# Each weight tile of the own-row projections multiplied as two 64-column halves in two column groups

## The chip, the cores and the metric

One Trainium2 chip. The program runs on all 8 of its cores at once; each core computes its share of the rows and nothing is exchanged between them. The metric is the device time in microseconds (us) of the slowest core. The median of three runs of the kernel before is 502.19 us (502.15 to 503.67).

## What is computed

One layer of a streaming encoder, on 512 prompt rows and 32 sample rows of width 1024, all in float32:

```python
h = rmsnorm(x)
c_q, c_kv, k_r, q_b, k_b, v_b, gate_a, gate_b = split(h @ w_in)
o_a = latent attention of (c_q, c_kv, k_r), block-causal     # branch A
o_b = attention over own chunk + 8 chunks before, with bias  # branch B
merged = sigmoid(gate_a) * (o_a @ w_a_proj) + sigmoid(gate_b) * (o_b @ w_b_proj)
x = x + merged @ w_out
# PEER: per row 8 heads x 16 experts out of 16384, by two product keys
q = rmsnorm(x) @ w_query                                     # 1024 -> 8 x 256
top-16 of the pair sums of q . sub_keys -> idx, g = softmax
x = x + sum_k g_k * gelu(h . expert_u[idx_k]) * expert_v[idx_k]
x = x + sigmoid(rmsnorm(x) @ w_ple_gate) * (p @ w_ple_proj)
y = rmsnorm(x)
```

## The kernel before

**Division.** A core owns 64 prompt rows and 4 sample rows, 68 together (`R`). Keys, values and latents of all 544 rows (`T`) are computed on every core; queries, gates, output projections and everything behind them only for the own 68 rows.

**The own-row projections.** They hold the weights stationary in tiles of 128 x 128 and stream the 68 own rows, transposed (128 features x 68), so that the result comes out with the features on the partitions. For output tile `m` and input tile `c` the multiply is `w[:, c, m*128:(m+1)*128]` by `rows[:, c, :]`, accumulated over `c` into 68 columns of a PSUM bank. These are: `cq` (24 multiplies), the four gate panels and `bq` (32 each; with `cq` 184 on the normed rows `hn`), the two `up` blocks (12 each on `cqT`), `a_proj` (32 on `oAT`), `b_proj` (32 on `oBT`), `out` (64 on `mergedT`), and `query0` to `query3` (32 each on `hfT`). The helper `columns_out` (L481) serves `cq`, the gates, `up`, `bq` and `a_proj`; `b_proj` (L737), `out` (L749) and `query_of` (L806) have loops of their own.

**Panels.** Weights come in panels of up to 2 MB through a ring of five slots. SyncE issues them in a fixed order written by hand (`PANELS`, `USED`), each when the panel before it in its slot has been used. `query0` takes the slot of `a_proj` and so waits for `a_out` 2, the end of the a projection; behind it in SyncE's queue stand the keys, `ple_proj`, `query1`, `query2` (waits for `b_out` 3), `query3` and `ple0` (wait for `out_out` 4).

**Order on TensorE.** It is the order of the code. In the front, own-row blocks alternate with `band_keys(0..7)` (L495, L497, L503: K for all rows, each value split in a high and a low part) and with small transposes. `band_values`, both attentions and their transposes follow. Then `a_proj`, `b_proj`, `out`, and PEER.

**PEER.** `schedule()` writes the steps of PEER: query0, scores of unit 0, norms (L789, L792), the repeated rows (L781), the routing of unit 0 on VectorE in 16 parts, meanwhile query1, scores of unit 1 and query2 on TensorE, then 68 picks. A pick gathers 128 expert rows of 8 KB (1 MB, POOL, L430, six buffers), takes a dot product per row on VectorE (L1559), a gelu on ScalarE, builds a diagonal of weights on VectorE (L1494), and adds the second halves of the rows by multiplies with that diagonal (L902). Buffers are freed by the pick's last multiply. query3 stands behind pick 6.

**Two column groups today.** L902 and L789 already write the two halves of a bank's partitions (0 to 63 and 64 to 127) with 64-column stationaries, one directly behind the other; so do the products of single heads, L131 on `oL` and on `bandV`, where a head has 4 or 8 trace entries before the next head takes the other half.

Of the kernel before, what the change touches and what calls it, by code (L numbers as in the profile page):

```python
# [24 lines left out]
P = 128  # L25
D = 1024
KD = D // P
# [5 lines left out]
R = CH + OS  # L33
OWN = SEQ - CH
QL, KVL, NOPE, ROPE = 384, 256, 64, 32
HEADS, PAIRS = 8, 4
# [98 lines left out]
def layer(nc, d):  # L135
    with ExitStack() as outer:
# [10 lines left out]
        ps = outer.enter_context(nc.psum_tensor("banks", [P, 8, 512], F32))  # L147
# [6 lines left out]
        hfT = sb(outer, "hfT", [P, KD, R])  # L154
# [4 lines left out]
        with ExitStack() as c:  # L159
# [41 lines left out]
            with ExitStack() as late:  # L201
# [6 lines left out]
                oBT = sb(late, "oBT", [P, PAIRS, R])  # L208
                mergedT = sb(late, "mergedT", [P, KD, R])
# [3 lines left out]
        with ExitStack() as c:  # L213
# [20 lines left out]
            at = sb(c, "at", [P, 2, TOPK], U32)  # L234
# [65 lines left out]
        B_AT = [(b, slice(j * R, (j + 1) * R)) for b, n in ((2, 4), (3, 2), (4, 2)) for j in range(n)]  # L300
        OUT_AT = [(b, slice(j * R, (j + 1) * R)) for b, n in ((6, 4), (7, 2), (0, 1), (1, 1)) for j in range(n)]
# [16 lines left out]
        with nc.Block("layer") as block:  # L318
# [115 lines left out]
            def _(pe):  # L434
# [8 lines left out]
                for c in range(KD):  # L443
                    pe.wait_ge(S("lat_high_ready"), c // 2 + 1)
                    pe.wait_ge(S("high_ready"), c + 1)
                    for t in range(TT - 1):
                        nc.tensor.matmul(ps[:, 2 + t, 0:LATU], h_high[:, c, t * P:(t + 1) * P], lat_high[:, c, :],  # L447
                                         start=c == 0, stop=False)
                    pe.wait_ge(S("low_ready"), c + 1)
                    for t in range(TT - 1):  # L450
                        nc.tensor.matmul(ps[:, 2 + t, 0:LATU], h_low[:, c, t * P:(t + 1) * P], lat_high[:, c, :],
                                         start=False, stop=False)
                    pe.wait_ge(S("lat_low_ready"), c // 2 + 1)
                    for t in range(TT - 1):
                        last = nc.tensor.matmul(ps[:, 2 + t, 0:LATU], h_high[:, c, t * P:(t + 1) * P], lat_low[:, c, :],
                                                start=False, stop=c == KD - 1)
# [4 lines left out]
                for c in range(KD):  # L461
                    for a in range(4):
                        last = nc.tensor.matmul(ps[32 * a:32 * a + SAMP, 6, 0:LATQ], h_tail[:, c, SEQ - OWN:T - OWN],
                                                latw[:, c, LATQ * a:LATQ * (a + 1)], start=c == 0, stop=c == KD - 1)
# [4 lines left out]
                for j, first, (t0, m) in [(i, 0, (i * P, P)) for i in range(TT - 1)] + [(TT - 1, 32 * a, (SEQ, SAMP)) for a in range(4)]:  # L469
                    last = nc.tensor.matmul(ps[first:first + m, 7, 300 + j:301 + j], square[:, 0, t0:t0 + m],  # L470
                                            const[:, C_ONES:C_ONES + 1], start=True, stop=True)
                last.then_inc(S("rcol_out"), 1)
                for i in (1, 0):
                    nc.tensor.matmul(ps[:, (0, 7)[i], 0:H2], const[:, C_ONES:C_ONES + P], square[:, 0, halves(i)],
                                     start=True, stop=True).then_inc(S("summed"), 1)

                def columns_out(bank, w, rows, n, first=0):

                    for m in range(n):
                        for c in range(rows.shape[1]):  # L480
                            last = nc.tensor.matmul(ps[:, bank, m * R:(m + 1) * R], w[:, c, first + m * P:first + (m + 1) * P],  # L481
                                                    rows[:, c, :], start=c == 0, stop=c == rows.shape[1] - 1)
                    return last

                def band_keys(i):
# [66 lines left out]
                for i in range(2):  # L552
                    for a in range(4):
                        last = nc.tensor.matmul(ps[32 * a:32 * a + ROPE, 6, i * R:(i + 1) * R], rope_q[:, ROPE * i:ROPE * (i + 1)],
                                                const[0:R, C_IDENT:C_IDENT + R], start=True, stop=True)
# [13 lines left out]
                for f in range(NC):  # L569
                    for j in range(PAIRS):  # L570
                        for hh in range(2):
                            r = slice(64 * hh, 64 * hh + 64)
                            last = nc.tensor.matmul(ps[:, (6, 7, 2, 3)[2 * f + hh], j * R:(j + 1) * R],
                                                    ukT[r, j, f * P:(f + 1) * P], qnT[r, j, :], start=True, stop=True)
# [13 lines left out]
                for f in range(NC):  # L588
                    for t in range(4):
                        last = turned(ps[:, 5 + f, t * P:(t + 1) * P], lat[:, t, f * P:(f + 1) * P], P)  # L590
# [66 lines left out]
                for b in range(KB):  # L657
                    n = min(P, MLAK - b * P)
# [75 lines left out]
                w = panel("b_proj", PAIRS, D)  # L734
                for m in range(KD):
                    for p in range(PAIRS):
                        last = nc.tensor.matmul(ps[:, *B_AT[m]], w[:, p, m * P:(m + 1) * P], oBT[:, p, :],  # L737
                                                start=p == 0, stop=p == PAIRS - 1)
                    if m in (3, 5, 7):
                        last.then_inc(S("b_out"), 1)  # L740

# [3 lines left out]
                for m in range(KD):  # L745
                    for c in range(KD):
                        if m == 0 and c in (0, 4, 6):
                            pe.wait_ge(S("merged"), 1 + max(0, c // 2 - 1))
                        last = nc.tensor.matmul(ps[:, *OUT_AT[m]], w[m // 4][:, c, (m % 4) * P:(m % 4 + 1) * P], mergedT[:, c, :],  # L749
                                                start=c == 0, stop=c == KD - 1)  # L750
                    if m in (3, 5, 6, 7):
                        last.then_inc(S("out_out"), 1)

# [42 lines left out]
                def query_of(j):  # L796

                    await_panel(f"query{j}")
                    w = panel(f"query{j}", KD, 512)
                    if j >= 2:  # L800
                        pe.wait_ge(S("qTS_in"), j - 1)
                    for m in range(4):
                        for c in range(KD):
                            if j == 0 and m == 0:
                                pe.wait_ge(S("hfT_in"), c + 1)
                            last = nc.tensor.matmul(ps[:, 2 + j % 2, m * R:(m + 1) * R], w[:, c, m * P:(m + 1) * P], hfT[:, c, :],  # L806
                                                    start=c == 0, stop=c == KD - 1)
                    last.then_inc(S("query_out"), 1)

                def scores(u):  # L810
# [920 lines left out]
```

## Time and profile before

| what | value |
| --- | --- |
| median of the runs | 502.19 us |
| the profiled execution, its own time | 503.0 us |
| its span (core 1, the slowest) | 501.2 us |
| spans of the eight cores | 489.6 to 501.2 us |
| TensorE multiplies busy, core 1 | 405.7 us, 81% |
| TensorE weight loads busy | 273.4 us |
| VectorE, ScalarE, POOL busy | 214.8, 116.7, 107.6 us |
| moved by DMA | 125.66 MB, 250 GB/s over the span |
| L481 on `hn` | 368 entries, 49.9 us |
| L806 (query0 to query3) | 256 entries, 48.5 us |
| L749 (out) | 128 entries, 14.5 us |

Times are microseconds from the start of the span. A float32 multiply of the code shows in the trace as two pairs of a weight load (PEld) and a multiply (PE), so 184 multiplies of `columns_out` on `hn` are 368 entries. Busy time is the union of the entries; the mean length of one entry (307 ns for L481) is its latency, since entries overlap. The granted clock is a share of 2.4 GHz.

### The profile page before, as it was taken

What the parts mean: (1) busy time and instruction counts of PE and PEld (TensorE: products, weight loads), DVE (VectorE), ACT (ScalarE), POOL (GpSimd) and SP (SyncE); (2) the same over time, 40 slices, a digit from 0 to 9 for tenths busy, and PEclk for the clock granted to TensorE, in tenths of its full rate; (3) what the DMA queues carried; (4) which work ended last, traced back from release to release, by engine and by line L of the source; (5) the groups of instructions that cost most, each with busy time, mean ns of one, the idle gap of its engine ahead of it and who ended that gap; (6) DMA issues with size and microseconds to landing.
All of it is one profiled execution on the core that took longest, in us unless ns stands there. A gap on an engine that the chain in (4) does not pass through costs nothing.

```text
span 501.2 us, 6104 instructions; the slowest of 8 cores (489.6 to 501.2 us)
## 1 busy us (share of the span) xinstructions
PE 405.7 (81%) x2437; PEld 273.4 (55%) x2437; DVE 214.8 (43%) x574; ACT 116.7 (23%) x247; POOL 107.6 (21%) x92
## 2 busy tenths in 40 slices
PE   0999999999999898999999596675666667667474
PEld 0999999998585436999997292041110001112022
DVE  1953011001410624111643763677777644464642
ACT  2881001114211323001210401311311200041544
POOL 2430000004000000001131503244444444335200
PEclk9988888888888898999655957588655555969788
DMA  7999445938402809499896974999999999999910
GB/s 200 340 322 346 159 169 169 294 140 278 147 0 65 282 1 282 145 299 352 308 299 210 299 288 162 320 335 344 337 343 341 341 327 337 340 324 347 378 39 21
DMA packets 18268, 125.66 MB, mean 251 GB/s; under 512 B 3680, under 2 KB 5284, under 8 KB 6448
## 3 DMA queue, kind: packets, MB, share of 16 engines
q0 software_dynamic: 9792, 71.31, 41.5%
q1 hardware_dynamic: 8448, 53.97, 32.9%
q8 instruction: 19, 0.31, 0.2%
q14 instruction: 9, 0.07, 0.0%
HBM read 124.63 MB, written 0.88 MB: 250 GB/s over the span
## 4 chain that ended last, share of the span: by engine, by line
PE 61%; DMA 25%; issue 5%; DVE 5%; ACT 2%; POOL 1%; SPq 0%; ACTq 0%; DVEq 0%; POOLq 0%
DMA expert_rows<-in_uv,idx 22%; PE banks L481 12%; PE banks L806 10%; PE banks L131 6%; PE banks L902 5%; PE banks L749 3%; DMA expert_rows<-in_uv,idxS 2%; PE banks L495 2%; PE banks L497 2%; PE banks L503 2%; PE banks L517 2%; PE banks L612 2%; PE banks L525 2%; PE banks L519 2%; DVE expert_rows L1559 1%
## 5 line engine op out<-in xcount | busy, mean ns | idle before, releaser
L902 PE MATMUL banks<-expert_rows,diag 128*64 128x512 f32 x256 | 102.6, 909 | 68.0 <-DVE diag L1494 67.8
L430 POOL DMA_INDIRECT expert_rows<-in_uv,idx x64 | 80.6, 1259 | 144.5 <-PE banks L902 116.7
L1559 DVE SCALAR_TENSOR_TENSOR expert_rows<-expert_rows,hf_rep 128x1024 f32<-128x1024 f32 x64 | 78.3, 1224 | 66.5 <-DMA expert_rows<-in_uv,idx 66.1
L902 PEld LDWEIGHTS banks<-expert_rows,diag 128*64 128x64 f32 x256 | 17.9, 183 | 144.4 <-DVE diag L1494 137.4
L1149 ACT ACTIVATE act<-pre,small 128x1 f32<-128x1 f32 x68 | 19.7, 294 | 143.7 <-DVE expert_rows L1559 143.5
L481 PE MATMUL banks<-hn,ring 128*128 128x68 f32 x368 | 49.9, 307 | 0.0
L481 PEld LDWEIGHTS banks<-hn,ring 128*128 128x128 f32 x368 | 49.6, 223 | 0.2 <-issue 0.2
L806 PEld LDWEIGHTS banks<-hfT,ring 128*128 128x128 f32 x256 | 47.8, 294 | 1.5 <-issue 1.5
L806 PE MATMUL banks<-hfT,ring 128*128 128x68 f32 x256 | 48.5, 382 | 0.0
L412 POOL TENSOR_TENSOR ring_low<-ring,w_high 128x2048 fp32r<-128x2048 f32 x2 | 10.0, 4993 | 90.6 <-ACT w_high L1037 82.1
L1494 DVE TENSOR_SCALAR diag<-const,act,g 128x64 f32<-128x64 f32 x64 | 19.8, 310 | 16.1 <-ACT act L1149 16.0
L447 PE MATMUL banks<-lat_high,h_high 128*128 128x288 f32 x32 | 6.9, 348 | 11.7 <-ACT lat_high L970 11.7
L1223 DVE TENSOR_TENSOR bandK<-banks,rstd 128x272 f32<-128x272 f32 x8 | 3.5, 442 | 29.5 <-PE banks L503 29.4
L420 POOL MEMSET qTS<- 128x576 f32 x1 | 0.6, 582 | 70.9 <-DVE hfT L1401 70.9
L749 PE MATMUL banks<-mergedT,ring 128*128 128x68 f32 x128 | 14.5, 275 | 0.0
L749 PEld LDWEIGHTS banks<-mergedT,ring 128*128 128x128 f32 x128 | 14.4, 192 | 0.0
L447 PEld LDWEIGHTS banks<-lat_high,h_high 128*128 128x128 f32 x32 | 5.8, 236 | 11.7 <-ACT lat_high L970 11.7
L1203 DVE SCALAR_TENSOR_TENSOR h_low<-ring,gain,h_high 128x544 fp32r<-128x544 f32 x8 | 6.4, 799 | 11.9 <-ACT h_high L967 11.9
L1308 DVE TENSOR_REDUCE small<-banks 32x1 f32<-32x1056 f32 x1 | 1.2, 1246 | 23.6 <-PE banks L131 23.6
L495 PE MATMUL banks<-h_high,w_high 128*128 128x272 f32 x64 | 11.2, 324 | 0.0
L1013 ACT ACTIVATE gateT<-banks 128x272 f32<-128x272 f32 x4 | 1.6, 398 | 40.1 <-PE banks L481 40.1
L1149 ACT ACT_TABLE_LOAD x8 | 10.3, 1283 | 0.1
(287 smaller groups left out, 587.9 us busy)
## 6 DMA issues: line engine op xcount, KB each, us to landing
ring<-in_gate SPq DMA_DIRECT2D x4, 2048.0 KB, 15.7
ring<-in_query SPq DMA_DIRECT2D x4, 2048.0 KB, 20.9
ring<-in_out SPq DMA_DIRECT2D x2, 2048.0 KB, 11.0
ring<-in_xT SPq DMA_DIRECT2D x4, 544.0 KB, 8.5
ring<-in_bk SPq DMA_DIRECT2D x1, 2048.0 KB, 16.7
ring<-in_up SPq DMA_DIRECT2D x1, 2048.0 KB, 19.2
ring<-in_bq SPq DMA_DIRECT2D x1, 2048.0 KB, 11.1
ring<-in_bv SPq DMA_DIRECT2D x1, 2048.0 KB, 14.4
```

What stands on the lines that cost most here:

```text
L131: last = nc.tensor.matmul(out, lhs, rhs, start=j == 0, stop=j == n - 1)
L430: nc.gpsimd.indirect_dma_start(buf[:, i % BUFS, :], None, d["uv"], bass.IndirectOffsetOnAxis(which, 0)).then_inc(S(f"expert_in{i % BUFS}") ...
L447: nc.tensor.matmul(ps[:, 2 + t, 0:LATU], h_high[:, c, t * P:(t + 1) * P], lat_high[:, c, :], start=c == 0, stop=False)
L481: last = nc.tensor.matmul(ps[:, bank, m * R:(m + 1) * R], w[:, c, first + m * P:first + (m + 1) * P], rows[:, c, :], start=c == 0, stop=c ...
L495: nc.tensor.matmul(out, w_high[:, c, f], h_high[:, c, t], start=c == 0, stop=False)
L497: nc.tensor.matmul(out, w_high[:, c, f], h_low[:, c, t], start=False, stop=False)
L749: last = nc.tensor.matmul(ps[:, *OUT_AT[m]], w[m // 4][:, c, (m % 4) * P:(m % 4 + 1) * P], mergedT[:, c, :], start=c == 0, stop=c == KD - 1)
L806: last = nc.tensor.matmul(ps[:, 2 + j % 2, m * R:(m + 1) * R], w[:, c, m * P:(m + 1) * P], hfT[:, c, :], start=c == 0, stop=c == KD - 1)
L902: last = nc.tensor.matmul(ps[64 * n:64 * n + 64, 0, :], diag[:, i % 4, :], vector, start=False, stop=i == len(items) - 1)
L1149: nc.scalar.activation(act_[:, i % 4:i % 4 + 1], pre[:, i % 4:i % 4 + 1], ACT.Gelu, scale=norm_of(j)).then_inc(S("activated"), 1)
L1494: tensor_scalar(diag[:, i % 4, 0:pairs.shape[1]], pairs, act_[:, i % 4:i % 4 + 1], weight, ALU.mult, ALU.mult).then_inc(S("diag_ready"), 1)
L1559: nc.vector.scalar_tensor_tensor(row, row, 1.0, (repS if step[1] == SAMPLE_UNIT else rep)[:, :], ALU.mult, ALU.mult, accum_out=pre[:, i % ...
```

## The change

The helper `two_tiles` replaces one multiply by two: columns 0 to 63 of the weight tile are held stationary and written to partitions 0 to 63 of the same PSUM columns, columns 64 to 127 to partitions 64 to 127. Both stream the same rows and have the same start and stop flags. The second one carries the semaphore where there was one. All own-row projections go through it; nothing else changes.

```diff
+                def two_tiles(bank, at, w, col, rows, start, stop):
+
+                    for n in range(2):
+                        last = nc.tensor.matmul(ps[64 * n:64 * n + 64, bank, at], w[:, col + 64 * n:col + 64 * n + 64], rows,
+                                                start=start, stop=stop)
+                    return last
+
                 def columns_out(bank, w, rows, n, first=0):
 
                     for m in range(n):
                         for c in range(rows.shape[1]):
-                            last = nc.tensor.matmul(ps[:, bank, m * R:(m + 1) * R], w[:, c, first + m * P:first + (m + 1) * P],
-                                                    rows[:, c, :], start=c == 0, stop=c == rows.shape[1] - 1)
+                            last = two_tiles(bank, slice(m * R, (m + 1) * R), w[:, c, :], first + m * P, rows[:, c, :],
+                                             c == 0, c == rows.shape[1] - 1)
                     return last
...
-                        last = nc.tensor.matmul(ps[:, *B_AT[m]], w[:, p, m * P:(m + 1) * P], oBT[:, p, :],
-                                                start=p == 0, stop=p == PAIRS - 1)
+                        last = two_tiles(*B_AT[m], w[:, p, :], m * P, oBT[:, p, :], p == 0, p == PAIRS - 1)
...
-                        last = nc.tensor.matmul(ps[:, *OUT_AT[m]], w[m // 4][:, c, (m % 4) * P:(m % 4 + 1) * P], mergedT[:, c, :],
-                                                start=c == 0, stop=c == KD - 1)
+                        last = two_tiles(*OUT_AT[m], w[m // 4][:, c, :], (m % 4) * P, mergedT[:, c, :], c == 0, c == KD - 1)
...
-                            last = nc.tensor.matmul(ps[:, 2 + j % 2, m * R:(m + 1) * R], w[:, c, m * P:(m + 1) * P], hfT[:, c, :],
-                                                    start=c == 0, stop=c == KD - 1)
+                            last = two_tiles(2 + j % 2, slice(m * R, (m + 1) * R), w[:, c, :], m * P, hfT[:, c, :],
+                                             c == 0, c == KD - 1)
```

The order of the work stays, and SyncE's instructions are the same. On TensorE each row of own-row multiplies has twice the count at half the width. In the front, before (name of the result, its sources, rows x columns of the result, and how many in a row):

```order
L503 MATMUL banks<-h_high,ring_low 128x272 x8
L481 MATMUL banks<-hn,ring 128x68 x32
L481 MATMUL banks<-cqT,ring 128x68 x24
L495 MATMUL banks<-h_high,w_high 128x272 x8
L497 MATMUL banks<-h_low,w_high 128x272 x8
```

and with the change:

```order
L510 MATMUL banks<-h_high,ring_low 128x272 x8
L480 MATMUL banks<-hn,ring 64x68 x64
L480 MATMUL banks<-cqT,ring 64x68 x48
L502 MATMUL banks<-h_high,w_high 128x272 x8
L504 MATMUL banks<-h_low,w_high 128x272 x8
```

The block of gate0 and the two up blocks keep their place between two band-key blocks, 56 multiplies becoming 112 half multiplies. On TensorE from the a projection to query1, before:

```order
L481 MATMUL banks<-oAT,ring 128x68 x16
L440 MATMUL banks<-const,oS 128x128 x4
L481 MATMUL banks<-oAT,ring 128x68 x16
L737 MATMUL banks<-oBT,ring 128x68 x32
L749 MATMUL banks<-mergedT,ring 128x68 x64
L806 MATMUL banks<-hfT,ring 128x68 x32
L768 MATMUL banks<-const,xT_own 64x128 x8
L822 MATMUL banks<-keys,qT 64x128 x4
L789 MATMUL banks<-const,x_square 64x1 x16
```

and with the change:

```order
L480 MATMUL banks<-oAT,ring 64x68 x32
L440 MATMUL banks<-const,oS 128x128 x4
L480 MATMUL banks<-oAT,ring 64x68 x32
L480 MATMUL banks<-oBT,ring 64x68 x64
L480 MATMUL banks<-mergedT,ring 64x68 x128
L480 MATMUL banks<-hfT,ring 64x68 x64
L773 MATMUL banks<-const,xT_own 64x128 x8
L827 MATMUL banks<-keys,qT 64x128 x4
L794 MATMUL banks<-const,x_square 64x1 x16
```

Here too only count and width moved; all of them are now issued by line 480 of the helper.

## Rows read from the trace of the kernel before

**Rows 1.** Spans of three cores and their mean granted clock

```profile
core 1: 501.2 us, clock 0.769
core 5: 500.9 us, clock 0.762
core 6: 490.5 us, clock 0.781
```

**Rows 2.** The chain that ended last, core 1: shares by engine

```profile
PE 61%; DMA 25%; issue 5%; DVE 5%; ACT 2%; POOL 1%; SPq 0%; ACTq 0%; DVEq 0%; POOLq 0%
```

**Rows 3.** The chain in order of time, core 1: start us, us, what

```profile
38.03 6.34 PE banks L481 x48
44.37 1.18 PE banks L495 x8
...
48.94 1.33 PE banks L495 x8
...
52.50 14.87 PE banks L481 x112
...
258.11 13.87 PE banks L806 x64
...
328.17 4.58 PE banks L131 x32
```

**Rows 4.** The same chain over 186 to 243 us

```profile
190.56 2.11 PE banks L131 x32
...
195.03 2.66 PE banks L131 x64
...
199.66 3.72 PE banks L481 x32
...
203.81 3.52 PE banks L481 x32
...
214.49 14.29 PE banks L749 x128
228.78 7.15 PE banks L806 x64
...
237.38 0.93 PE banks L789 x30
238.31 1.88 PE banks L792 x16
```

**Rows 5.** Stretches, core 1: us, engines busy (x), PEclk, DMA share, GB/s

```profile
52.50:67.40 14.90, 14.90 (x113) 14.90 (x113) 0.44 (x1) 0.79 (x2) 0.00 (x0) 0.81 0.54 176
...
190.60:192.70 2.10, 2.10 (x33) 1.97 (x34) 1.00 (x2) 0.00 (x0) 0.00 (x0) 0.50 1.06 187
203.80:207.30 3.50, 3.50 (x35) 3.50 (x33) 0.50 (x3) 0.00 (x0) 0.00 (x0) 1.00 0.02 5
...
211.00:250.00 39.00, 39.00 (x363) 38.57 (x361) 13.61 (x60) 4.59 (x10) 2.83 (x4) 0.89 0.97 323
...
262.00:275.50 13.50, 13.50 (x57) 10.71 (x58) 4.65 (x15) 1.12 (x5) 1.35 (x1) 0.50 0.65 222
...
296.00:309.40 13.40, 12.46 (x48) 7.50 (x47) 5.02 (x17) 1.12 (x5) 4.01 (x4) 0.62 0.28 94
309.40:479.00 169.60, 105.94 (x364) 24.39 (x364) 104.82 (x273) 37.95 (x84) 66.88 (x51) 0.68 0.98 336
```

**Rows 6.** A stretch of core 6

```profile
252.00:468.00 216.00, 143.67 (x577) 46.62 (x576) 136.21 (x374) 48.92 (x111) 82.91 (x68) 0.69 0.97 332
```

**Rows 7.** A stretch of core 5

```profile
290.00:310.00 20.00, 18.87 (x76) 13.59 (x75) 7.96 (x30) 1.12 (x5) 4.30 (x6) 0.57 0.41 152
```

**Rows 8.** SyncE's issues in order of time, core 1: start us, us, what

```profile
207.37 0.33 SPq L330 DMA_DIRECT2D ring<-in_query  x1
```

**Rows 9.** Groups of TensorE entries by shape: out<-in, stationary, moving, xcount | busy us, mean ns

```profile
L131 PE MATMUL banks<-oL,ring 128*64 128x68 f32 x32 | 2.1, 324 | 1.7 <-DVE oL L1364 1.7
L792 PE MATMUL banks<-x_square,const 128*128 128x4 f32 x16 | 1.9, 254 | 0.0
...
L789 PE MATMUL banks<-const,x_square 128*64 128x1 f32 x32 | 1.1, 195 | 0.0
```

## The prediction

> **What bounds the kernel now.** Read in this order: the spans of the cores, the chain of waits, its pieces in order of time, the stretches with clock and DMA rate, and SyncE's issues.
>
> The spans [rows 1] tell which core to follow: cores 1 and 5 end last, core 6 ends 10.7 us before core 1. The shares of the chain [rows 2] give 61% to TensorE and 25% to DMA, but that is an average over two halves with different limits. In order of time the chain stays on TensorE, multiply after multiply, to 272 us [rows 3, 4], and TensorE never waits for a weight panel. The front, to the a projection at 199.66 us, is TensorE-bound; the own-row blocks alone take 48 and 112 entries in 6.34 and 14.87 us [rows 3]. An entry is one row of the trace; each float32 multiply of the code makes two, so the 208 own-row multiplies of the front (24 + 128 + 32 on hn, 24 on cqT) are 416 entries.
>
> From 211 us it is different. SyncE issues query0's panel at 207.37 us, when the second a block is done [rows 8], and from there the DMA engines run at 323 and 336 GB/s with two dips: 222 GB/s over 262 to 275.5 us and 94 GB/s over 296 to 309.4 us [rows 5]. Core 6 moves its gathers at 332 GB/s over 216 us without such a dip [rows 6], and that is its 10.7 us. So the rear, 211 to 479 us, is bound by bytes, and TensorE counts there only where its blocks hold up the six gather buffers.
>
> **The change, part by part.** 464 multiplies with a 128-column stationary become 928 with 64 columns. Semaphores, panels, waits and all other engines stay; the streamed elements per column group stay. What changes is the time of one old entry, now a pair of half entries in two column groups.
>
> *What an entry costs now.* With 68 moving columns 132.6 ns in the front (21.21 us / 160, clock 0.81) [rows 3, 5], 112 ns at full clock, 2.4 GHz (7.15 us / 64) [rows 4], and 217 ns at 1.2 GHz (13.87 us / 64) [rows 3]. With four moving columns it still costs 117 ns (1.88 us / 16) [rows 4, 9]. So the moving columns do not set it: the load of 128 columns does.
>
> *What a pair costs.* Three kinds of row of this kernel already work in two column groups. L789, 64-column stationary, one moving column: 30 entries, 15 pairs, in 0.93 us, 62 ns a pair [rows 4, 9]. The oL block, 64-column stationary and 68 moving columns, the very shape of the change: 16 pairs in 2.11 us at clock 0.50, 132 ns [rows 4, 5, 9], where the 128-wide entry takes 217 ns. The bandV block, whose heads change column group only every eight entries: 32 pairs in 2.66 us, 83 ns at full clock [rows 4]. In the new code the two halves stand directly behind each other, as in L789, so I take 62 ns at full clock, 76 ns at clock 0.81 (62 / 0.8125) and 132 ns at 1.2 GHz. The bounds at 0.81 are 66 ns (exactly half) and 102 ns (83 / 0.8125, as badly paired as bandV).
>
> *Changes of width.* Some 13 block edges to the first query block now go between 128 and 64 columns. The row: eight entries of L495 behind a narrow block take 1.33 us, behind an own-row block 1.18 us [rows 3], so an edge costs 0.15 us at most, 2 us in all. The 62 ns hold two such edges for 15 pairs, so long blocks should come out nearer 71 ns at 0.81; that 5 ns on 416 pairs, 2.1 us, is the allowance, and nothing is added. The Trainium skill (TensorEngine Tiling (Array Packing), Key Properties) says that changing the tiling mode drains TensorE, which speaks against this change; if that drain came on top of the 76 ns, the time would be 2 us longer.
>
> *Front.* 416 x (132.6 - 76) = 23.5 us off the path (27.7 and 12.7 us at the bounds). All of it shows, since what else is in the front hangs on TensorE. *a projection.* 64 entries in 3.72 + 3.52 us become 64 x 62 ns: 3.3 us less (3.7 and 1.9 at the bounds). Both lie before query0's issue, which so moves from 207.4 to 180.6 us: **26.8 us**.
>
> *b, out, query0.* 256 entries x (112 - 62) = 12.8 us. I cost these at nothing. The cover is the DMA stream behind query0's issue, whose start they do not move; they bring the gathers' indices earlier, into a stream that is already full. If the stream had room, up to 12.8 us more would show.
>
> *query1 to query3.* 192 entries. On core 1 they run at clock 0.50 and make the dips: TensorE is late for the first picks, and query3 stands between picks. At 335 GB/s the dips are worth 13.5 x (1 - 222/335) + 13.4 x (1 - 94/335) = 4.6 + 9.6 = 14.2 us. With blocks of 8.4 us (64 x 132 ns) or 4 us (at full clock) in place of 13.9 the first dip goes and about a third of the second stays: 11 us. Core 5 has one dip, 152 GB/s over 20 us, worth 10.9 us, of which I take 8 [rows 7].
>
> *What is late next.* The panels. query0's own panel would land some 9.5 us after its issue, and the out block would end 11 us after it; query1 and query2 should be waited for by one or two us each. That is inside the DMA stream and costs nothing more.
>
> **Sum.** Core 1: 501.2 - 26.8 - 11 = 463.4 us; core 5: 500.9 - 26.8 - 8 = 466.1 us. Which core gets the low clock changes from run to run; I take 464 us as the slowest span. The profiled execution took 503.0 us, 1.8 more than its span, and the median of the runs is 0.8 lower, so 1 us is added: **465 us**.
>
> **The rivals.**
>
> *A, the halves pair badly* (12 in 100). The reordering that pairs L789 might fail on blocks with new weights every multiply. Price as bandV: 12.7 + 1.9 us, and 8 us of dips: 478.6 + 1, say 480 us. For it: the bandV row. Against it: the oL row.
>
> *B, slower: the halves go one after the other* (6 in 100). Column groups would then only double the instructions. The nearest row is the block of 32-column stationaries in one group: 143 ns an entry with 128 moving columns (4.58 us / 32) [rows 3], so a lone half with 68 columns costs about 76 ns, a pair 152 ns. Then 416 x 19 ns = 8 us in the front, 2.6 us in the a block, and some 4 us of deeper dips: 517 us. It decides from a pair cost of 133 ns in the front. Lower bound no loss, upper bound 266 ns (a half as dear as a whole), far above. Against it: the L789 and oL rows, where pairs overlap. The Trainium skill (TensorEngine Tiling (Array Packing), Instruction Overhead) advises against taking the tiling factor from a dimension that is already small, as a multiply has a floor of about 60 cycles; the one-column pairs at 62 ns show no such doubling here.
>
> *C, every saved TensorE nanosecond shows* (3 in 100). 23.5 + 3.3 + 12.8 + 192 x (217 - 132) = 56 us, 446 us. Against it: 84.3 MB follow query0's issue (39 us x 323 GB/s of panels and 216 us x 332 GB/s of gathers [rows 5, 6]). At 336 GB/s they need 251 us from 184 us on, 3.6 us behind the issue as now, then the 22 us of end that core 1 has behind 479 us: 457 us at the earliest.
>
> *D, something in the front holds up the shorter TensorE chain* (3 in 100): a panel such as gate1, or the doubled instruction stream. Half of the front's gain lost: 478 us. Against it: over 52.5 to 67.4 us the DMA engines move 176 GB/s [rows 5], half of what they can, so panels have slack.
>
> **Numbers.** The forecast has 76 in 100, its own range 457 to 473 us. With A it holds 88; 455 to 480 us leaves out B, part of C and the tails. Faster by more than 0.3% (about 1.5 us, what a measurement here can tell) 0.93, within 0.3% 0.01, slower 0.06.
>
> **What would show it.** Own-row blocks of the front at 70 to 80 ns a pair, 64 pairs in 4.5 to 5 us instead of 8.5; the a block starting near 176 us on core 1 and query0's issue near 180.6; DMA above 320 GB/s from there to the last gather near 441 us, without a stretch under 200 GB/s. The chain should leave TensorE some 30 us before query3. I am wrong on the pairing if half entries of one group start over 100 ns apart in the front; wrong on the bound of the rear if gathers end much later than 257 us after query0's first bytes, or if DMA shows dips and the time is still lower.

## The result and the profile after

The change takes 467.16 us (median of four runs, 465.74 to 468.54), the kernel before 502.17 us in the same series: ratio 0.9344, 95% interval 0.9128 to 0.956. On another chip, with six runs, it took 468.98 us against 503.54, ratio 0.9322 (0.9296 to 0.9347). On a third, where TensorE's front ran at full clock, both kernels were shorter: 455.34 against 480.94 us, ratio 0.9509 (0.9432 to 0.9586). Medians are of all runs; ratios and intervals leave out runs in which one half of the chip's cores was held at a lower clock and took longer.

The forecast was 465 us. The profiled execution took 468.54 us; its slowest core is now core 5. Three cores of it, to compare with [rows 1]:

```profile
core 1: 443.3 us, clock 0.804
...
core 5: 466.7 us, clock 0.764
core 6: 455.0 us, clock 0.775
```

In the shares of its chain, against [rows 2], TensorE fell from 61 to 51% and DMA rose from 25 to 30%. The "issue" share, time in which an engine waited for nothing that the profile shows, rose from 5 to 9%: that is new, and stands in no term of the forecast's sum (its rival D names a doubled instruction stream, for the front alone).

```profile
PE 51%; DMA 30%; issue 9%; DVE 6%; ACT 2%; POOL 1%; SPq 0%; ACTq 0%; DVEq 0%
```

The chain in order of time in the front, core 5 (start us, us, what), against [rows 3]:

```profile
36.74 3.51 PE banks L480 x96
40.24 1.33 PE banks L502 x8
...
48.54 7.28 PE banks L480 x204
55.81 1.46 issue
57.27 0.93 PE banks L480 x19
...
61.77 4.62 PE banks L480 x128
...
82.50 4.20 PE banks L480 x115
86.70 1.46 issue
88.15 0.65 PE banks L480 x13
```

96 half entries, which are 48 pairs, take 3.51 us where 48 whole entries took 6.34: 73 ns a pair. The longer blocks give 72 ns (4.62 us / 64). But two blocks are torn in the middle by 1.46 us of "issue" each. The same view from the a projection to the first gather, against [rows 4]:

```profile
179.41 2.15 PE banks L480 x64
...
182.14 6.67 PE banks L480 x216
...
189.33 4.10 issue
193.44 6.84 PE banks L480 x64
...
201.00 4.00 PE banks L480 x127
205.01 2.20 issue
207.21 3.00 PE banks L480 x89
...
211.75 2.96 issue
...
227.68 1.16 POOL expert_rows L430
```

Here the holes take 2.2 to 4.1 us. Between 201.00 and 205.01 us the pairs run at 63 ns (4.00 us / 64); then nothing is issued. Stretches of the same core (us, engines busy (x), PEclk, DMA share, GB/s), against [rows 5, 7]:

```profile
189.33:193.44 4.11, 0.01 (x3) 0.01 (x2) 0.00 (x0) 0.00 (x0) 0.00 (x0) 0.89 0.93 327
...
193.44:200.27 6.83, 6.83 (x128) 6.69 (x128) 0.88 (x4) 0.00 (x0) 0.00 (x0) 0.56 0.96 267
...
184.20:227.70 43.50, 33.01 (x764) 32.18 (x762) 14.18 (x61) 5.15 (x13) 1.58 (x3) 0.84 0.91 304
...
280.00:310.00 30.00, 20.32 (x80) 7.18 (x80) 21.67 (x67) 6.66 (x16) 11.83 (x10) 0.73 0.99 343
310.00:444.00 134.00, 85.83 (x284) 17.33 (x280) 79.87 (x202) 29.73 (x66) 50.53 (x40) 0.64 0.98 336
```

In the first row TensorE has nothing (0.01 us busy in 4.11) while the DMA engines are full. The 6.83 us after it are 64 pairs (128 entries, of which the chain counts 64) mostly at 1.2 GHz (granted clock 0.56), 107 ns each. The last two rows show that the dip of core 5 [rows 7] is gone: 343 GB/s over 280 to 310 us.

**Where the 34.2 us of core 5 went.** All pairs of numbers here are core 5 before and core 5 after. query0's panel is issued at 210.8 and at 184.2 us: 26.6 us earlier. From there to the last gather's landing it is 266.7 us before (477.5) and 259.7 after (443.9): 7.0 us. From the last gather to the end 23.4 and 22.8 us. The sum, 26.6 + 7.0 + 0.6, is the difference of the spans, 500.9 - 466.7.

### The profile page after: what moved, and what is told of

It reads as the page before. It is cut to its first block, busy times and chain, and to the rows that moved or that the text cites. A ratio compares the mean times of both kernels' runs of the same rounds, so it can differ in the third digit from the quotient of the medians.

```text
span 466.7 us, 7960 instructions; the slowest of 8 cores (443.3 to 466.7 us)
## 1 busy us (share of the span) xinstructions
PE 349.2 (75%) x3365; PEld 209.8 (45%) x3365; DVE 215.5 (46%) x574; ACT 117.0 (25%) x247; POOL 105.1 (23%) x92
## 4 chain that ended last, share of the span: by engine, by line
PE 51%; DMA 30%; issue 9%; DVE 6%; ACT 2%; POOL 1%; SPq 0%; ACTq 0%; DVEq 0%
DMA expert_rows<-in_uv,idx 26%; PE banks L480 11%; PE banks L131 7%; PE banks L907 5%; DMA expert_rows<-in_uv,idxS 3%; PE banks L502 2%; PE banks L504 2%; PE banks L510 2%; PE banks L619 2%; PE banks L524 2%; PE banks L526 2%; PE banks L532 2%; PE banks L931 2%; PE banks L440 2%; DMA ring<-in_latent 1%
## 5 line engine op out<-in xcount | busy, mean ns | idle before, releaser
L907 PE MATMUL banks<-expert_rows,diag 128*64 128x512 f32 x256 | 104.2, 914 | 79.3 <-DVE diag L1499 79.1
L430 POOL DMA_INDIRECT expert_rows<-in_uv,idx x64 | 78.0, 1218 | 138.8 <-PE banks L907 108.0
L1154 ACT ACTIVATE act<-pre,small 128x1 f32<-128x1 f32 x68 | 19.8, 294 | 158.2 <-DVE expert_rows L1564 158.2
L480 PE MATMUL banks<-hn,ring 128*64 128x68 f32 x736 | 27.3, 244 | 1.5 <-issue 1.5
L480 PEld LDWEIGHTS banks<-hn,ring 128*64 128x64 f32 x736 | 26.2, 156 | 2.7 <-issue 2.7
L1499 DVE TENSOR_SCALAR diag<-const,act,g 128x64 f32<-128x64 f32 x64 | 19.8, 310 | 3.3 <-ACT act L1154 3.2
L480 PE MATMUL banks<-hfT,ring 128*64 128x68 f32 x512 | 18.2, 236 | 2.4 <-issue 2.4
L480 PEld LDWEIGHTS banks<-hfT,ring 128*64 128x64 f32 x512 | 18.0, 150 | 3.9 <-issue 3.9
L480 PE MATMUL banks<-mergedT,ring 128*64 128x68 f32 x256 | 11.4, 264 | 4.8 <-issue 4.8
L447 PE MATMUL banks<-lat_high,h_high 128*128 128x288 f32 x32 | 6.8, 345 | 10.2 <-ACT lat_high L975 10.2
L480 PEld LDWEIGHTS banks<-mergedT,ring 128*64 128x64 f32 x256 | 10.9, 175 | 5.3 <-issue 5.1
L1313 DVE TENSOR_REDUCE small<-banks 32x1 f32<-32x1056 f32 x1 | 1.2, 1245 | 23.6 <-PE banks L131 23.6
L502 PE MATMUL banks<-h_high,w_high 128*128 128x272 f32 x64 | 11.2, 325 | 0.0
L447 PEld LDWEIGHTS banks<-lat_high,h_high 128*128 128x128 f32 x32 | 5.8, 234 | 10.2 <-ACT lat_high L975 10.2
L504 PE MATMUL banks<-h_low,w_high 128*128 128x272 f32 x64 | 10.3, 310 | 0.0
## 6 DMA issues: line engine op xcount, KB each, us to landing
ring<-in_up SPq DMA_DIRECT2D x1, 2048.0 KB, 19.8
```

The source lines that it names most:

```text
L430: nc.gpsimd.indirect_dma_start(buf[:, i % BUFS, :], None, d["uv"], bass.IndirectOffsetOnAxis(which, 0)).then_inc(S(f"expert_in{i % BUFS}") ...
L480: last = nc.tensor.matmul(ps[64 * n:64 * n + 64, bank, at], w[:, col + 64 * n:col + 64 * n + 64], rows, start=start, stop=stop)
L502: nc.tensor.matmul(out, w_high[:, c, f], h_high[:, c, t], start=c == 0, stop=False)
L504: nc.tensor.matmul(out, w_high[:, c, f], h_low[:, c, t], start=False, stop=False)
L907: last = nc.tensor.matmul(ps[64 * n:64 * n + 64, 0, :], diag[:, i % 4, :], vector, start=False, stop=i == len(items) - 1)
L1154: nc.scalar.activation(act_[:, i % 4:i % 4 + 1], pre[:, i % 4:i % 4 + 1], ACT.Gelu, scale=norm_of(j)).then_inc(S("activated"), 1)
```

## The experiments

The leading theory, number 1 in the quotes: pairing shortens the front, the rear is bound by the bytes behind query0's issue, and the dips are the only other thing to win. Its rivals came from the prediction and, later, from the new "issue" holes. Twelve runs were made on three chips; ratios are against the kernel before on the same chip. On the chips of experiments 1 to 8 the front ran at full clock, so their times are compared with a before of 483.18 us (1 to 4) and 480.94 us (5 to 8).

### 1. Halves only in the front

```diff
-                        last = two_tiles(*B_AT[m], w[:, p, :], m * P, oBT[:, p, :], p == 0, p == PAIRS - 1)
+                        last = nc.tensor.matmul(ps[:, *B_AT[m]], w[:, p, m * P:(m + 1) * P], oBT[:, p, :],
+                                                start=p == 0, stop=p == PAIRS - 1)
```

and likewise in `out` and `query_of`.

> Halves only in cq, the gates, up, bq and the a projection; b_proj, out and query0 to query3 whole as before. Theory 1 (behind query0's issue the time is set by the bytes that follow it): query0 is issued when it is with the change, near 184 us on the slow cores, the dips of the DMA rate around query1 to query3 come back in part, 467 to 477 us, most likely 471. Theory 2 (every nanosecond of TensorE on its chain shows): 256 entries x 54 ns and 192 x 85 ns come back, less the 10 us of gaps that the changed kernel shows in its last blocks, about 487 us.

467.21 us, ratio 0.9671 (0.9627 to 0.9715). The expectation had reckoned with a front at clock 0.81, so its 467 us met this number by chance: query0 is issued at 169.9 us and not near 184. The dip comes back, on core 3 while query3 runs at 1.2 GHz (second row):

```profile
217.00:255.00 38.00, 28.78 (x126) 17.43 (x126) 26.36 (x87) 7.44 (x18) 10.00 (x9) 0.63 0.99 334
255.00:270.00 15.00, 14.88 (x58) 9.67 (x57) 4.32 (x13) 1.12 (x5) 3.41 (x4) 0.57 0.20 69
270.00:300.00 30.00, 16.95 (x64) 6.34 (x64) 18.70 (x56) 5.81 (x14) 12.38 (x10) 0.72 1.00 327
```

From query0's issue to the last gather (439.1) it takes 269 us on this core; 15 us at 69 GB/s instead of 335 are worth 15 x (1 - 69/335) = 11.9 us.

### 2. Whole tiles in b, out and query0 only

> Halves everywhere but in b_proj, out and query0. Theory 1 (gaps from late instruction blocks): with half the instructions in this stretch the gaps of 1 to 4 us in it vanish, and the stretch from the end of the a projection to the end of query0 takes as long as with halves, 28 to 30 us; the time is 467 us within 2. Theory 2 (gaps have another cause, such as a late panel or merged sums): the gaps stay, the stretch takes 28.6 + 10 us, and the time rises by some 4 us or more.

456.3 us, ratio 0.9459 (0.9412 to 0.9505): by the ratios 10.2 us less than experiment 1 ((0.9671 - 0.9459) x 483.18), and only the halves of query1 to query3 differ. In b, out and query0 there is no hole, and from the end of the a projection to the end of query0 it takes 28.7 us, as theory 1 had it. On core 4, its slowest, query0's issue is at 170.6 us and the last gather lands at 429.6, 259 us later. The three blocks without halves cost nothing that the end shows.

### 3. Halves only in the rear

```diff
-                            last = two_tiles(bank, slice(m * R, (m + 1) * R), w[:, c, :], first + m * P, rows[:, c, :],
-                                             c == 0, c == rows.shape[1] - 1)
+                            last = nc.tensor.matmul(ps[:, bank, m * R:(m + 1) * R], w[:, c, first + m * P:first + (m + 1) * P],
+                                                    rows[:, c, :], start=c == 0, stop=c == rows.shape[1] - 1)
```

> The opposite: cq, the gates, up, bq and the a projection whole, halves in b_proj, out and the queries. Theory 1 (bytes behind query0's issue): query0 is issued at 207 to 210 us as before, only the dips of the DMA rate get smaller, 492 to 498 us. Theory 2 (every nanosecond of TensorE shows): 256 x 54 ns and 192 x 85 ns less 10 us of gaps, about 482 us.

469.45 us, ratio 0.9722 (0.9671 to 0.9773), so 13.7 us less than before where the expectation had 4 to 10. The halves of the rear are worth nearly as much as those of the front on a chip with a full clock. On core 6, the slowest, the last gather lands 258 us after query0's issue (185.9 to 443.9 us), as in experiment 2.

### 4. The two halves apart

All input tiles for columns 0 to 63 of an output tile first, then all for columns 64 to 127: the same instructions, but eight (or three, or four) of one column group in a row.

```diff
-                        for c in range(rows.shape[1]):
-                            last = two_tiles(bank, slice(m * R, (m + 1) * R), w[:, c, :], first + m * P, rows[:, c, :],
-                                             c == 0, c == rows.shape[1] - 1)
+                        last = two_sums(bank, slice(m * R, (m + 1) * R), w, first + m * P, rows)
```

> The same halves in another order: for each output tile first all multiplies of columns 0 to 63 over the input tiles, then all of columns 64 to 127. If a half finds its partner only when it stands next to it, the price per pair is that of the bandV block, 83 ns at full clock, 102 ns at 0.81: front 12 us longer, about 480 us. If the halves of one group run alone, 140 to 150 ns a pair, about 510 us. If TensorE finds partners 16 entries away, the time stays at 467 us within 2.

466.43 us, ratio 0.9647 (0.9599 to 0.9694), 10.1 us over experiment 2 on the same chip. One block of 64 pairs in the front in the chain, first here (core 3, clock 1.00), then in the change itself (core 2 of the chip of experiments 5 to 8, clock 1.00):

```profile
63.09 6.46 PE banks L484 x128
```

```profile
69.31 3.94 PE banks L480 x128
```

101 ns a pair apart, 62 ns side by side, 112 ns for the whole entry [rows 4]. The order of the halves carries the gain. The expectation had 83 ns at full clock for this order; it is dearer, nearly as dear as the whole entry.

### 5. The change, on the chip of experiments 6 to 8

> The changed kernel as it is, to stand beside the others of this call. Theory (bytes behind query0's issue): the last gather ends 257 to 260 us after query0's issue and the span 22 to 23 us later. Where the front runs at clock 0.81 that is 467 us, where it runs at 1.0, as in the four runs before, query0 is issued near 171 us and the time is 455 to 458 us, a ratio of 0.945 like that of the kernel with b_proj, out and query0 whole.

455.34 us, ratio 0.9509. On core 2, its slowest, query0's issue is at 170.8 us, the last gather lands at 428.9, 258 us later. Beside the 456.3 us of experiment 2 this is no difference that counts.

### 6. Quarters: four column groups of 32 columns

```diff
-                    for n in range(2):
-                        last = nc.tensor.matmul(ps[64 * n:64 * n + 64, bank, at], w[:, col + 64 * n:col + 64 * n + 64], rows,
+                    for n in range(4):
+                        last = nc.tensor.matmul(ps[32 * n:32 * n + 32, bank, at], w[:, col + 32 * n:col + 32 * n + 32], rows,
```

> Each weight tile as four stationaries of 32 columns in four column groups, so that a tile costs 16 instructions in place of 8 (halves) or 4 (whole). The load of a quarter is shorter still, the streamed rows the same. If only loads and streams count, a set of four costs what a pair costs or less, and the time is that of the changed kernel. If instruction blocks arrive in time only at a limited rate, gaps as after every 256th instruction appear in every block: with one block of 256 instructions in 7 us, 16 tiles take 7 us where halves took 1.2 to 2, and the time is above that of the kernel before, by 20 us or more.

518.69 us (median of five runs, 511.66 to 522.35), some 30 to 40 us over the kernel before, as the second half of the expectation had it. The chain of core 3, in the front and then in the out block:

```profile
54.55 2.10 PE banks L480 x128
56.64 1.63 issue
58.27 2.10 PE banks L480 x127
...
215.74 3.27 PE banks L480 x128
219.01 3.75 issue
222.76 3.85 PE banks L480 x128
226.61 4.63 issue
```

A hole comes after every 128 entries. 128 entries are 128 weight loads and 128 multiplies, 256 instructions. In the out block each 256 begin 7.0 and 8.5 us after the last ones (215.74, 222.76, 231.25), whether TensorE needs 3.3 us for them or 3.9. In the change the same block gives 7.6 and 6.2 us (193.44, 201.00, 207.21). And between holes a set of four costs 2.10 us / 32 = 66 ns, no less than a pair: four groups gain nothing over two, and double the instructions.

### 7 and 8. query0's panel earlier, in the change and with whole tiles in b, out and query0

```diff
-           ("out1", 4), ("query0", 1), ("query1", 3), ("query2", 0), ("query3", 2), ("ple0", 4)]
+           ("out1", 4), ("query0", 3), ("query1", 1), ("query2", 0), ("query3", 2), ("ple0", 4)]
```

> The changed kernel with the slots of query0 and query1 exchanged, so that SyncE issues query0 when the band cache has been used (before the a projection) and not behind it, some 5 us earlier. If bytes behind query0's issue set the time, the stream starts 5 us earlier and the time falls by up to 5 us, less if TensorE's way to the first gather indices, which does not move, now opens a hole. If not, nothing changes (within 1 us).

> The same exchange of slots with b_proj, out and query0 whole and halves elsewhere. Query0 is issued 5 us earlier; TensorE's way to the first indices is as long as with halves throughout, because fewer instruction blocks are late. The time is that of the exchange alone within 2 us, about 4 us under the changed kernel.

455.94 us, ratio 0.9483 (0.9402 to 0.9564), for the first; the second took 454.09, 454.63, 467.06 and 473.74 us, too scattered for an interval. Neither gains what was expected of it (up to 5 and about 4 us) on the 455.34 of experiment 5, though the panel goes out 4.6 to 6.8 us before the end of the a projection and not behind it (in the first at 164.2 us on core 6, where the projection ends at 170.5). What is won at the start of the stream is lost in a hole ahead of the first gather: on core 6, 26 GB/s over 210 to 220 us.

### 9. The instruction count shifted by 128

```diff
+                    for k in range(16 if rows.shape[1] == KD and n == NQ else 0):
+                        two_tiles(bank, slice(0, R), w[:, 0, :], first, rows[:, 0, :], True, True)
```

> The change with 32 more half multiplies at the head of the cq block (the first tile again, 16 times, its result written over), so TensorE issues 128 more instructions before everything behind. Theory 1 (the holes inside the own-row blocks are late instruction blocks, which begin at fixed instruction numbers 256 apart): the holes stay at the same counts of loads and multiplies from the start of the program (1198, 2218, 3988, 4244, 4500, each to within some 5), and so lie 128 instructions, 32 half multiplies, earlier in the code; the hole of about 2.5 us in the up blocks moves to their beginning or into the gate block ahead of them, the one of 3 to 4.4 us in the out block moves 32 half multiplies forward, to near its head. Theory 2 (something that belongs to the place in the code, such as a bank, a panel or a wait there): they stay with their multiply, and the counts grow by 128 to 1326, 2346, 4116, 4372 and 4628. Time: 1 to 2 us more than the change by either.

472.2 us, ratio 0.9397 (0.9366 to 0.9428); experiment 10, the change on the same chip, has 0.9322, so it costs 3.2 us where 1 to 2 were expected. Holes of over 0.9 us inside the own-row blocks up to query0, by the count of weight loads and multiplies in the trace ahead of them (to within 1):

| kernel | counts at the holes |
| --- | --- |
| the change, slowest core of experiment 5 | 1198, 2218, 3988, 4244, 4500 |
| the change, slowest core of the first profile | the same without 4244, where the hole is 0.73 us |
| the change, slowest core of experiment 10 | 2218, 3988, 4500 |
| shifted, all cores | 4500 on all eight, 4244 and 2728 on six, 4756 on five, 688, 1198 and 1454 on one or two |

They keep to one grid with a step of 256 (3988, 4244, 4500, 4756); none sits at 2346, 4116, 4372 or 4628, where theory 2 had them. Within the out block the hole at 4244 now falls 128 instructions earlier. The expectation was wrong in one more thing: the holes at 2218 and 3988 are gone and others, 2728 and 4756, have come. These points of the grid still lie inside own-row blocks (a gate block and b_proj). What differs is when the packet came. On core 3 TensorE now worked 9.1 us on the 256 instructions ahead of the first point (76.85 to 85.93 us; in the change, core 5, 5.9 us, 80.80 to 86.70), and the packet had landed at 82.25 us. The one for the second point started 1.0 us after TensorE had entered the 256 ahead of it, and not 5.7 us as in the change. So a point of the grid is where a hole can be; whether it is there depends on the packet. The chain of core 3 through three of them:

```profile
94.39 3.36 PE banks L480 x90
97.75 3.51 issue
101.26 2.42 PE banks L480 x33
...
195.32 3.28 issue
198.61 4.00 PE banks L480 x128
202.61 3.56 issue
206.17 5.64 PE banks L480 x127
```

So the holes belong to the instruction stream, which reaches TensorE in blocks of 256, and not to a panel, a bank or a wait of the program. The number of packets in the instruction queue says the same: 19 before, 23 in experiments 1 and 3, 24 in experiment 2, 26 in the change, 27 here and 41 with quarters, where TensorE's weight loads and multiplies divided by 256 are 19.0, then 22.8 and 22.5, 24.3, 26.3, 26.8 and 40.8.

### 10 and 11. The change, and whole tiles in b, out and query0, on one chip

> The change again, as the yardstick of this chip. Theory 1: query0's issue to the last gather takes 257 to 260 us on the cores without a stretch under 200 GB/s; 455 us where the front runs at full clock, 467 where half of the cores are held at 0.81.

> Whole tiles in b, out and query0, halves elsewhere, beside the change on the same chip. Theory 1 (b, out and query0 gain nothing from halves, since their instructions come late, and are hidden behind the gathers' stream anyway): within 2 us of the change, no hole in the three blocks, 28 to 29 us from the end of the a projection to the end of query0 in both. Rival (the halves of these blocks do bring the indices forward): 3 us or more slower than the change.

468.98 us (0.9296 to 0.9347) and 469.9 us (0.9318 to 0.9402), 0.9 us apart, within both intervals. The chain of the slowest core of each from the b or out block to the first gather, the change first (core 1), then the other (core 5):

```profile
193.03 3.38 issue
...
203.43 4.00 PE banks L480 x127
207.43 2.47 issue
...
214.46 2.68 issue
...
230.19 1.16 POOL expert_rows L430
```

```profile
186.79 7.29 PE banks L744 x64
194.09 14.29 PE banks L756 x128
208.38 7.15 PE banks L814 x64
...
227.51 1.16 POOL expert_rows L430
```

From the end of the a projection to the end of query0 it takes 25.0 us with halves (187.9 to 212.9) and 28.7 with whole tiles (186.8 to 215.5), where the working had 12.8 us between them. The hole at 214.46 us, behind query0, takes the rest: the first gather is issued 42.3 and 40.7 us after the a projection. Before, on core 1, it was 41.1 us (207.3 to 248.5). On these cores halves bring the indices no earlier at all. Over all eight it is 36.1 to 43.4 us with halves and 40.7 to 41.7 with whole tiles, so some cores are earlier and some later.

Core 3 of experiment 10 has the shortest way, 36.1 us (first gather at 219.13 us), and shows what an earlier gather is worth:

```profile
215.00:219.00 4.00, 3.04 (x88) 2.90 (x90) 3.65 (x15) 1.93 (x6) 0.00 (x0) 1.00 1.02 334
219.00:225.00 6.00, 3.70 (x126) 3.57 (x124) 0.17 (x1) 1.67 (x2) 4.79 (x5) 1.00 0.98 328
```

The stream is full before and behind it, and the last gather lands 254.8 us after query0's issue. On core 3 of experiment 11, with 40.7 us, it lands 256.2 us after it: 4.6 us earlier with the indices, 1.4 us earlier at the end.

### 12. query0's panel earlier in the kernel before

> The kernel before, with the ring slots of query0 and query1 exchanged, so that query0's panel is issued some 4 us earlier (its slot is free one a block sooner) and TensorE's work is untouched. If the bytes behind query0's issue alone set the end: 3.5 to 4.5 us less than the kernel before, ratio 0.992. If TensorE's path to the first gathers is as long as the bytes ahead of them (as the exchange within the change suggests): within 1.5 us of the kernel before, with a hole of DMA ahead of the first gather.

503.64 us, ratio 0.9982 (0.9951 to 1.0014): no difference, though the issue moved by more than was expected, to 199.1 us on core 1 (before 207.4). Two stretches of its core 1:

```profile
206.80:240.00 33.20, 33.20 (x336) 33.10 (x337) 7.81 (x35) 1.50 (x4) 1.56 (x2) 1.00 0.97 324
240.00:250.00 10.00, 10.00 (x92) 9.67 (x86) 6.28 (x27) 3.09 (x6) 1.16 (x1) 0.83 0.15 57
```

10 us at 57 GB/s are 10 x (1 - 57/324) = 8.2 us, just what the issue had won; before, the DMA engines moved 322 GB/s over the same 10 us. The first gather is issued when it was before (248.65 and 248.47 us). So the panels between query0's issue and the first gather last about as long as TensorE and VectorE need for the indices. An earlier start of the panels alone leaves the end where it was; that shorter work on the indices alone would do the same is borne out by core 3 above, but no kernel tried it by itself.

## Why the prediction was right, and where it was not

**The pair.** Forecast 76 ns at clock 0.81 and 62 ns at 2.4 GHz; measured 72 to 73 (the working itself named 71 for long blocks) and 62 to 63. The oL and L789 rows were the right ones to read it from. Experiment 4 shows why bandV was the wrong one: the price grows with the number of entries of one column group in a row. At full clock it is 62 ns where the groups alternate, 66 with four in a row (oL, 132 ns at half the clock), 83 with eight (bandV) and 101 with sixteen. Rival A was the price of an order that the change does not have.

**The front.** Forecast 23.5 us. On core 5 the six stretches of own-row blocks, 416 old entries, went from 55.3 to 30.4 us of multiplies, 24.9 us. Two holes take back 2.9 us. Five edges cost 0.15 us each (four times L502 x8 takes 1.33 us behind an own-row block where L495 x8 took 1.18, and L619 behind the last one 8.62 where it took 8.46), 0.8 us in all, as the row in [rows 3] had it. That leaves 21.2 us for the change. The a block starts 23.6 us earlier. Core 5 also began its cq block 1.4 us earlier, and it had a clock of 0.81 and not 0.50 over the two small blocks ahead of the a projection (1.37 and 2.97 us instead of 2.10 and 4.49), 2.2 us; a block at 152.09 us took 1.3 us longer (13.19 us for 11.88), as the clock before was 1.00 there from 180 us on. So 23.5 was met partly by luck: the pairs were 1.4 us better than said, the holes were missing from the sum, and the clock gave some of them back.

The Trainium skill (TensorEngine Tiling (Array Packing), Key Properties) says that a change of tiling mode drains TensorE. These edges are what this case shows of it, and 0.15 us is their size; between the two halves, which share one mode, no such cost is seen at 62 ns a pair.

**The a projection and query0's issue.** Forecast 3.3 us and 26.8 us; measured on core 5 3.1 us (7.24 to 4.13 us) and 26.6 us. For core 1, on which the working was done, it did not come out: that core ran the front at full clock, issued query0 at 166.9 us and not at 180.6, and ended at 443.3 us and not at 463.4. The 465 us of the kernel rest on cores 2 to 5, which had 0.81 up to about 181 us as before and ended at 461.9 to 466.7 us. That enough cores kept this clock is luck as well: on the chip of experiment 5 none did, and the change took 455 us.

**b, out and query0, the step that failed.** The prediction had 256 entries x (112 - 62) = 12.8 us gained on TensorE and costed them at nothing, since the gathers' stream was full. The cost of nothing was right and the 12.8 us were not: on the slowest cores TensorE gained 3.7 us up to the end of query0 and nothing up to the first gather (experiments 10 and 11); on core 5 of the first profile the first gather came 43.5 us after the a projection, where before it came 40.6 us after it. The missing term is the supply of instructions. In the trace's DMA records of core 5 a 16 KB packet of the instruction queue lands, and 1.4 to 1.5 us later the hole ends: the packets land at 192.05, 199.57 and 205.75 us and the holes end at 193.43, 201.00 and 207.21. Both holes of the front end the same 1.4 us behind a packet. Before, the same 256 entries needed half the instructions, and on all eight cores no hole of over 0.9 us stood in an own-row block. Had the stream had room, as the prediction allowed for, "up to 12.8 us more" could not have come.

**"A stream that is already full."** This was the reason given, and experiments 7, 8 and 12 correct it. The stream was full because it was just long enough: the index path and the panels ahead of the gathers are about in balance in the kernel before and in the change, and an earlier start of the panels alone gains nothing.

**What is late next.** The prediction named the panels, query1's and query2's by one or two us each, and had the out block end 11 us after query0's issue. On core 5 TensorE waits for no panel; it waits for its own instructions, and the out block ends 19.8 us after the issue (204.0 us). As foreseen, this costs nothing at the end.

**The dips.** Forecast 8 us on core 5 and 11 on core 1; on core 5 7.0 us. Between experiments 1 and 2 they are worth 10.2 us, and in experiment 3 the rear alone gives 13.7 us. That mechanism was right, and the third of the second dip that was to stay on core 1 did not: in experiment 10, on another chip, core 1 needs 256.4 us from query0's issue to the last gather, where core 1 before needed 270.6, which is all of the 14.2 us.

**The rear's length.** Forecast 257 + 3.6 = 260.6 us from query0's issue to the last gather near 441 us; measured 259.7 and 443.9 on core 5, and 256 to 260 on the slowest core of the profiles in experiments 2, 3, 5 and 10, which have no dip. Core 5 ends at 466.7 us, where the working had 466.1.

**The rivals.** B is refuted by the pair price. C, 446 us, would have needed the halves' 12.8 us and a shorter stream. D, with a doubled instruction stream as one of its mechanisms, named the right thing and gave it the wrong size: 2.9 us of the front on core 5 instead of half of its gain, and some 9 us in b, out and query0, where they are hidden. With quarters the same mechanism decides, and the kernel is slower than before.

**The gain on a chip with full clock** is smaller, by the ratios some 24 us of 481 against 34 of 504. A part is plain: a pair saves 50 ns there and 60 at clock 0.81. And the holes are larger there: at 2218, 3.11 us on core 2 of experiment 5, 1.46 us in the chain above. No profile of the kernel before was taken on such a chip, so the rest of it stays open.

## What to carry to other kernels

If a float32 multiply streams few columns, here 68, two 64-column halves in two column groups, each pair side by side, nearly halve its time; with the halves apart most of that is gone, and quarters bring nothing more. Count instructions before splitting: here, with the DMA engines full, blocks of 256 instructions mostly began 6.2 to 8.5 us apart even where they held only 4 us of work, and no row of the kernel before shows it. Before costing a step at nothing because a stream covers it, ask if the stream is longer than the path beside it or only as long.

## What the hardware showed that was not expected

- TensorE's instructions come in blocks of 256, 16 KB each. The queue of instruction transfers in the profile's page, with halves:

```profile
q8 instruction: 26, 0.43, 0.4%
```

  The Trainium skill (Runtime: NRT & Kernel Launch, Instruction fetch mechanics) says that each engine fetches its next 16 KiB block of 256 instructions over a DMA queue of its own while it runs the present one, and that crossing a border is mostly hidden. The block agrees with the step of 256 in experiment 9. "Mostly hidden" fits the kernel before, and does not hold with halves: on core 5 five borders up to the first gather cost 1.5 to 4.1 us each. In core 5's records the packets behind these holes start 3.7 to 5.7 us after TensorE entered the block before; the packets between them that came in time start after 0.7 to 4.7 us. That would fit a fetch that is asked for only at the border and is then delayed by the other transfers; that is argued, not tested.
- Inside query1 and query2 the halves also stand still for 0.8 to 1.2 us at a time, up to four times in a row and some 10 instructions apart, while POOL issues the first gathers. It happens on some cores of the change and of experiments 2 and 11, and not with whole tiles in experiment 1. Its cause is open; it was not tried alone.
- The clock of the front differs by chip and core. Before, all eight cores have 0.81 from about 20 to 181 us, and so it is in experiment 10; in experiments 1 to 5, 7 and 8 it is 1.00. In all of them single stretches of 3 to 10 us fall to 0.50 on some cores. In the profiled execution of the change cores 0 and 1 had 1.00 throughout the front but for such stretches, cores 6 and 7 up to 95 us, and core 1 ended at 443.3 us, 23.4 us ahead of core 5.
